# Two-layer encoder trunk on 8 cores: folded group weights, the position transform by channel group, one output projection in the second layer

**Profiler page.** One profiled execution on the slowest core, in us unless ns is written; L12 is line 12 of the kernel. 1 busy time (PEld: TensorE's weight loads), 2 busy tenths in 40 slices (PEclk: granted clock), 3 DMA queues, 4 the chain that ended last, 5 costly groups with the idle time before them and its releaser, 6 DMA issues. The chain is left out here.

```text
span 5100.6 us, 60959 instructions; the slowest of 8 cores (4793.7 to 5100.6 us)
## 1 busy us (share of the span) xinstructions
PE 4279.9 (84%) x19776; PEld 1994.3 (39%) x19776; DVE 2157.0 (42%) x4158; ACT 1427.4 (28%) x2941; POOL 300.4 (6%) x500
## 2 busy tenths in 40 slices
PE   0029999999999999997599999999999955777667
PEld 0014444444444444443244444444444411544443
DVE  1123555544455545546343343333344333355544
ACT  2223222222122222221233343233333223322222
POOL 1100000000000000000000000000000033000000
PEclk9999999888888989998798899888888978888887
DMA  9965556445545545554465566555555487554443
GB/s 318 323 216 161 185 187 201 159 169 168 171 165 173 182 156 188 191 182 145 155 201 192 179 201 198 165 169 171 190 173 174 135 283 258 189 184 175 158 181 124
DMA packets 577505, 955.88 MB, mean 187 GB/s; under 512 B 25136, under 2 KB 418864, under 8 KB 571696
## 3 DMA queue, kind: packets, MB, share of 16 engines
q1 hardware_dynamic: 512432, 735.91, 44.7%
q0 software_dynamic: 64768, 216.07, 11.7%
HBM read 735.86 MB, written 216.01 MB: 187 GB/s over the span
## 5 line engine op out<-in xcount | busy, mean ns | idle before, releaser
L356 PE MATMUL bk<-s_hT,s_ring 128*128 128x512 bf16 x6144 | 1443.5, 402 | 21.1 <-DMA s_ring<-wb_in 18.2
L356 PEld LDWEIGHTS bk<-s_hT,s_ring 128*128 128x128 bf16 x6144 | 627.2, 102 | 835.2 <-issue 392.0
L731 PE MATMUL bk<-s_ringb,s_hTb 128*128 128x512 bf16 x3072 | 757.5, 413 | 2.5 <-ACT s_hTb L782 1.5
L728 PE MATMUL bk<-s_hTb,s_ringb 128*128 128x512 bf16 x2048 | 490.1, 406 | 0.0
L731 PEld LDWEIGHTS bk<-s_ringb,s_hTb 128*128 128x128 bf16 x3072 | 319.8, 104 | 427.4 <-issue 279.7
L380 PE MATMUL bk<-s_ring,s_YT 128*128 128x512 bf16 x2048 | 484.2, 402 | 0.6 <-DVE s_YT L581 0.6
L345 PE MATMUL bk<-s_ident,s_hb 128*128 128x128 bf16 x512 | 45.0, 262 | 363.8 <-DVE s_hb L475 331.8
L728 PEld LDWEIGHTS bk<-s_hTb,s_ringb 128*128 128x128 bf16 x2048 | 210.9, 103 | 276.3 <-issue 148.4
L380 PEld LDWEIGHTS bk<-s_ring,s_YT 128*128 128x128 bf16 x2048 | 209.7, 102 | 272.7 <-issue 129.2
L1133 PE MATMUL bk<-s_MCb,s_Tt 128*128 128x128 bf16 x1024 | 146.0, 369 | 134.0 <-DVE s_YDT L1256 131.1
L760 PE MATMUL bk<-s_Wc,s_YC 128*128 128x512 bf16 x1024 | 253.0, 414 | 0.0
(11 more groups left out here) (131 smaller groups left out, 4343.3 us busy)
## 6 DMA issues: line engine op xcount, KB each, us to landing
s_ring<-wb_in SPq DMA_DIRECT2D x192, 1024.0 KB, 6.9
s_ringb<-wb_in SPq DMA_DIRECT2D x160, 1024.0 KB, 5.5
s_ring<-wb_out SPq DMA_DIRECT2D x64, 1024.0 KB, 6.4
s_wf<-w_in SPq DMA_DIRECT2D x40, 1024.0 KB, 23.4
s_xn<-x SPq DMA_DIRECT2D x16, 2048.0 KB, 11.7
s_xr<-x SPq DMA_DIRECT2D x64, 512.0 KB, 7.0
X<-s_xr POOLq DMA_DIRECT2D x64, 512.0 KB, 6.1
s_xnb<-X SPq DMA_DIRECT2D x16, 2048.0 KB, 11.1
```

What stands on the lines that cost most here:

```text
L356: ins = e.matmul(out=bank(*key)[:], lhsT=sv[:, k, ec * 128:(ec + 1) * 128], rhs=hT[i % 2][:, k, :], start=(k == 0), stop=(k == 7))
L728: ins = e.matmul(out=bank(*key)[:], lhsT=sv[:, k, m * 128:(m + 1) * 128], rhs=h[:, k, :], start=(k == 0), stop=(k == 7))
L731: ins = e.matmul(out=bank(*key)[:], lhsT=h[:, k, m * 128:(m + 1) * 128], rhs=sv[:, k, :], start=(k == 0), stop=(k == 7))
```

**Starting point.**

| what | value |
|---|---|
| device time, median of 3 runs | 4846.9 us (4841.5 to 4893.74) |
| span of the profiled execution, slowest core (core 5) | 5100.6 us |
| span of the profiled execution, core 0 | 4818.3 us |
| mean granted TensorE clock, cores 0 to 3 / 4 to 7, as a share | 0.952 / 0.888 |
| busy on the slowest core: PE, VectorE, ScalarE | 84%, 42%, 28% |
| moved, slowest core | 955.88 MB, 187 GB/s |
| stages on core 0 (from the trace, to some 10 us): cast | 0 to 240 us |
| even layer | 240 to 2350 us |
| odd layer | 2350 to 3810 us |
| DFT over the residue | 3810 to 4060 us |
| rest of the transform, projection, last norm | 4060 to 4818 us |

**Computes.**

```python
def rmsnorm(x, g):
    x32 = x.astype(jnp.float32)
    y = x32 * lax.rsqrt(jnp.mean(x32 * x32, axis=-1, keepdims=True) + EPS)
    return (y * g.astype(jnp.float32)).astype(x.dtype)

def short_conv_mixer(h, gb, gc, w):
    u = gc * h
    s = u.shape[1]
    pad = CONV_K // 2
    up = jnp.pad(u, ((0, 0), (pad, pad), (0, 0)))
    y = up[:, 0:s] * w[0]
    for k in range(1, CONV_K):
        y = y + up[:, k:k + s] * w[k]
    return gb * y

def multiscale_pool_mixer(v, w_grp, scale):
    bsz, s, _ = v.shape
    v32 = v.astype(jnp.float32)
    cs = jnp.concatenate([jnp.zeros((bsz, 1, W_POOL), jnp.float32), jnp.cumsum(v32, axis=1)], axis=1)
    t = np.arange(s)
    outs = []
    for g, win in enumerate(POOL_WINDOWS):
        lo = np.clip(t - win // 2, 0, s)
        hi = np.clip(t + win - win // 2, 0, s)
        cnt = (hi - lo).astype(np.float32)
        csg = cs[:, :, g * POOL_DH:(g + 1) * POOL_DH]
        mean = (csg[:, hi] - csg[:, lo]) / cnt[None, :, None]
        outs.append(mean - v32[:, :, g * POOL_DH:(g + 1) * POOL_DH])
    d = jnp.stack(outs, axis=2)
    y = jnp.einsum('bsgc,gcd->bsgd', d, w_grp.astype(jnp.float32)).reshape(bsz, s, W_POOL)
    return (y * scale.astype(jnp.float32)).astype(v.dtype)

def chunked_sgu(u, v, g_norm, w_s, b_s):
    bsz, s, _ = v.shape
    v32 = v.astype(jnp.float32).reshape(bsz, s // CHUNK, CHUNK, SGU_HEADS, SGU_DH)
    mu = jnp.mean(v32, axis=-1, keepdims=True)
    var = jnp.mean(jnp.square(v32 - mu), axis=-1, keepdims=True)
    vn = (v32 - mu) * lax.rsqrt(var + EPS) * g_norm.astype(jnp.float32).reshape(SGU_HEADS, SGU_DH)
    mix = jnp.einsum('hqp,bnphd->bnqhd', w_s.astype(jnp.float32), vn)
    mix = mix + jnp.transpose(b_s.astype(jnp.float32))[None, None, :, :, None]
    return u * mix.reshape(bsz, s, W_SGU).astype(u.dtype)

def fourier_mixer(f, w_grp):
    bsz, s, _ = f.shape
    f32 = f.astype(jnp.float32).reshape(bsz, s, FNET_GROUPS, FNET_DH)
    spec = jnp.real(jnp.fft.fft2(f32, axes=(1, 3), norm='ortho')).astype(jnp.float32)
    y = jnp.einsum('bsgc,gcd->bsgd', spec, w_grp.astype(jnp.float32))
    return y.reshape(bsz, s, W_FNET).astype(f.dtype)

def even_layer(x, g, w_in, conv_w, pool_w, pool_scale, w_out):
    h = rmsnorm(x, g)
    p = jnp.einsum('bsd,de->bse', h, w_in)
    a_h, a_b, a_c, a_z, b_v, b_z = jnp.split(p, EVEN_SPLITS, axis=-1)
    y_a = short_conv_mixer(a_h, a_b, a_c, conv_w) * jax.nn.silu(a_z)
    y_b = multiscale_pool_mixer(b_v, pool_w, pool_scale) * jax.nn.silu(b_z)
    y = jnp.concatenate([y_a, y_b], axis=-1)
    return x + jnp.einsum('bse,ed->bsd', y, w_out)

def odd_layer(x, g, w_in, sgu_norm_g, sgu_ws, sgu_bs, fnet_w, w_out):
    h = rmsnorm(x, g)
    p = jnp.einsum('bsd,de->bse', h, w_in)
    c_u, c_v, c_z, d_f, d_z = jnp.split(p, ODD_SPLITS, axis=-1)
    y_c = chunked_sgu(c_u, c_v, sgu_norm_g, sgu_ws, sgu_bs) * jax.nn.silu(c_z)
    y_d = fourier_mixer(d_f, fnet_w) * jax.nn.silu(d_z)
    y = jnp.concatenate([y_c, y_d], axis=-1)
    return x + jnp.einsum('bse,ed->bsd', y, w_out)
```

**Change tried.**

- There is no cast stage. In the first block the weight chunks of the input projection are loaded by casting DMAs into the ring, used, and also saved as bf16 for the later blocks. The other weights are cast from DRAM to DRAM during the first blocks.
- The pool's group matrix is folded into the input projection's pool columns (it is linear and commutes with the mean over positions), and the channel DFT of the Fourier mixer into its columns ("fold"; a cosine and a sine half of 128 columns each, by the symmetry of real input). The pool's scale moves into the eviction. The even layer then has no matmuls of its own for the pool; a product of pooled value and gate on VectorE takes their place.
- The even layer's stage also takes the rows of its result two blocks later, normalises and transposes them for the odd layer, stores the transposed block (HT), computes the Fourier input (df) and scatters its rows by an index table (indirect DMA) into Fs, so that one layout serves both kinds of core.
- The transform runs by channel group of 256: DFT over the residue (64 of 128 residues, cosine and sine in one table), a scratch Ts laid out by group, position block, residue, channel, then the second DFT (c) and the mixing matrix (d), result Zs with channels first.
- The odd layer comes last: it reads HT, X1 and Zs, its Fourier gate comes out transposed, one output projection of 16 terms, add, last norm and store.

A count over the new code, in matmuls of 512 columns: 9216 in the even layer's stage (and 1024 of 128 columns), 384 in the transform (and 768 of 128 columns), 6144 in the odd layer (and 512 of 128 columns).

The diff replaces nearly all stages; this is its core, of the new code.

```diff
+    HT = dscr("HT", [NU, 128, 4096], BF16)
+    Fs = dscr("Fs", [NT, D], BF16)
+    Ts = dscr("Ts", [NG * 128 * NB, 256], BF16)
+    Zs = dscr("Zs", [D, NT], BF16)
...
 # even layer's stage: order of the PSUM groups
+            PART1 = (("ah", 0), ("ac", 4))
+            PART2 = (("ah", 1), ("ac", 5))
+            PART3 = (("bv", 8), ("bv", 9), ("bz", 10), ("bz", 11), ("az", 6), ("az", 7), ("ab", 2), ("ab", 3))
...
+            for i in range(NU + 2):
+                if i < NU:
+                    for kind, c in PART1:
+                        in_group(i, kind, c)
+                if i >= 2:
+                    order.extend(("t1", i - 2, r) for r in range(4))
+                if i < NU:
+                    for kind, c in PART2:
+                        in_group(i, kind, c)
+                if i >= 2:
+                    for c in (6, 7):
+                        order.extend(("df", i - 2, c % 2 * 4 + m) for m in range(4))
+                        loads.append(("df", i - 2, c, ("df", i - 2, c % 2 * 4 + 3)))
+                if i < NU:
+                    for kind, c in PART3:
+                        in_group(i, kind, c)
+                if i == 0:
+                    for c in (6, 7):
+                        order.extend(("fd", c, k) for k in range(8))
+                        loads.append(("fd", 0, c, None))
+                if i + 1 < NU:
...
 # TensorE
+                    def fold(name, c, wT, right):
+                        for k in range(8):
+                            reuse(e, name, c, k)
+                            for gg in range(2):
+                                for k2 in range(2):
+                                    m = (c % 2 * 2 + gg) * 2 + k2
+                                    ins = e.matmul(out=bank(name, c, k)[:, gg * 256:(gg + 1) * 256],
+                                                   lhsT=wT[:, m, k * 128:(k + 1) * 128], rhs=right(m),
+                                                   start=(k2 == 0), stop=(k2 == 1))
+                            ins.then_inc(*fill(name, c, k))
...
+                    def df(i, c):
+                        e.wait_ge(*slot_in("df", i, c))
+                        sv = slot("df", i, c)[:].rearrange("p (k e) -> p k e", k=8)
+                        for m in range(4):
+                            key = ("df", i, c % 2 * 4 + m)
+                            reuse(e, *key)
+                            for k in range(8):
+                                ins = e.matmul(out=bank(*key)[:], lhsT=h1T[:, k, m * 128:(m + 1) * 128], rhs=sv[:, k, :],
+                                               start=(k == 0), stop=(k == 7))
+                            ins.then_inc(*fill(*key))
...
+                                e.wait_ge(*evd("t", i, r))
+                            for kind, c in PART1:
+                                inproj(i, kind, c)
+                        if i >= 2:
+                            transposes("t1", i - 2, h1_done)
+                        if i < NU:
+                            for kind, c in PART2:
+                                inproj(i, kind, c)
+                        if i >= 2:
+                            for r in range(4):
+                                e.wait_ge(*evd("t1", i - 2, r))
+                            df(i - 2, 6)
+                            df(i - 2, 7)
+                        if i < NU:
+                            for kind, c in PART3:
+                                inproj(i, kind, c)
+                        if i == 0:
+                            e.wait_ge(wdfT_in, 16)
+                            e.wait_ge(dc_in, 16)
+                            for c in (6, 7):
+                                fold("fd", c, wdfT, lambda m: dcv[:, m % 2, :])
+                        if i + 1 < NU:
+                            transposes("t", i + 1, h_done)
+                        if 1 <= i <= NU:
+                            out(i - 1)
...
 # VectorE
+                    def norm1(i):
+                        statistics(1, SQ1[i])
+                        for r in range(4):
+                            if i + 2 < NU:
+                                e.wait_ge(*full("t", i + 2, r))
+                            elif i:
+                                e.wait_ge(*full("t1", i - 1, r))
+                            e.scalar_tensor_tensor(out=hb[r][:], in0=xr[r][:], scalar=rs[1][:, r:r + 1], in1=g1r[:],
+                                                   op0=ALU.mult, op1=ALU.mult).then_inc(h1_done, 1)
+                        e.memset(ss[1][:], 0.0).then_inc(ss1_zero, 1)
...
+                    def conv(j):
+                        p = j % 2
+                        e.wait_ge(edge_done, min(j + 2, NU))
+                        e.wait_ge(*evd("ab", j, 7))
+                        for ck in range(8):
+                            b = ck % 2
+                            e.wait_ge(t1_done, 8 * j + ck + 1)
+                            e.scalar_tensor_tensor(out=T1[b][:], in0=Ue[p][:, ck, 1:513], scalar=convw[:, ck * 3 + 1:ck * 3 + 2],
+                                                   in1=T1[b][:], op0=ALU.mult, op1=ALU.add).then_inc(*ch.up())
+                            e.wait_ge(*ch.now())
+                            e.scalar_tensor_tensor(out=T1[b][:], in0=Ue[p][:, ck, 2:514], scalar=convw[:, ck * 3 + 2:ck * 3 + 3],
+                                                   in1=T1[b][:], op0=ALU.mult, op1=ALU.add).then_inc(*ch.up())
+                            e.wait_ge(*ch.now())
+                            e.tensor_tensor(out=YG[p][:, ck, :], in0=T1[b][:], in1=YG[p][:, ck, :], op=ALU.mult
+                                            ).then_inc(conv_done, 1)
...
+                            td = TD[ck % 2]
+                            e.tensor_tensor(out=PA[:, 0:527], in0=v[:, 0:527], in1=v[:, 1:528], op=ALU.add).then_inc(*ch.up())
+                            cur, oth, width = PA, PB, 527
+                            for kk in range(1, g + 1):
+                                sh = 1 << kk
+                                width -= sh
+                                e.wait_ge(*ch.now())
+                                e.tensor_tensor(out=oth[:, 0:width], in0=cur[:, 0:width], in1=cur[:, sh:sh + width], op=ALU.add
+                                                ).then_inc(*ch.up())
+                                cur, oth = oth, cur
+                            off = 8 - w // 2
+                            e.wait_ge(*ch.now())
+                            e.scalar_tensor_tensor(out=td[:], in0=cur[:, off:off + 512], scalar=1.0 / w,
+                                                   in1=v[:, 8:520], op0=ALU.mult, op1=ALU.subtract).then_inc(*ch.up())
+                            for kind, c in ends:
+                                c0 = (kind * 4 + g) * 8
...
+                            e.tensor_tensor(out=YG[p][:, 8 + ck, :], in0=td[:], in1=YG[p][:, 8 + ck, :], op=ALU.mult
+                                            ).then_inc(pool_done, 1)
+                    e.memset(ss[1][:], 0.0).then_inc(ss1_zero, 1)
...
 # GpSimd
+                    for w in range(12):
+                        kind, i, c, last = loads[w]
+                        b = w % NRING
+                        if c == 8:
+                            e.dma_start(out=wbvT, in_=w_bvT.rearrange("p (m d) -> p m d", m=8)).then_inc(wbvT_in, 16)
+                            e.dma_start(out=poolw[:], in_=poolw_d).then_inc(poolw_in, 16)
+                        if c in (8, 9):
+                            continue
+                        slot_free(e, w)
+                        e.dma_start(out=ring[b][:].rearrange("p (k e) -> p k e", k=8),
+                                    in_=w_in0[:, c * 512:(c + 1) * 512].rearrange("(k p) e -> p k e", p=128)
+                                    ).then_inc(ring_cast[b], 16)
+                    e.dma_start(out=wdfT, in_=w_dfT.rearrange("p (m d) -> p m d", m=8)).then_inc(wdfT_in, 16)
...
+                    e.dma_start(out=DCb[:], in_=DC_d).then_inc(dc_in, 16)
+                    for q in range(4):
+                        e.dma_start(out=wb_out0[q * 512:(q + 1) * 512, :], in_=w_out0[q * 512:(q + 1) * 512, :]).then_inc(wout0_cast[q], 16)
+                    ncast = 0
+                    for i in range(1, NU + 2):
+                        if i <= 4:
...
+                            for h in range(2):
+                                rows = slice((i - 1) * 256 + h * 128, (i - 1) * 256 + (h + 1) * 128)
+                                for c0, c1 in ((0, 1024), (1024, 2048), (2048, 3072), (4096, 5120)):
+                                    e.dma_start(out=wb_in1[rows, c0:c1], in_=w_in1[rows, c0:c1]).then_inc(cast_out, 16)
+                                    ncast += 1
+                            rows = slice((i - 1) * 512, i * 512)
+                            e.dma_start(out=wb_out1[rows, :], in_=w_out1[rows, :]).then_inc(cast_out, 16)
+                            ncast += 1
+                        if i >= 2:
```

(171 more changed lines are left out.)

1286 lines of the change are left out of this document (559 added, 727 removed).

**Outcome.** Faster: a run takes 12.1% less time than it did.

| | before | after |
|---|---|---|
| device time, median | 4844.2 us (4 runs) | 4262.62 us (4262.21 to 4424.07, 4 runs) |
| ratio after / before | | 0.8786, 95% interval 0.8732 to 0.8839 |
| span of core 0 in the profiled execution | 4818.3 us | 4231.3 us |
| span of the slowest core there | 5100.6 us | 4260.8 us |
| TensorE instructions, slowest core | 19776 | 18176 |

One of the four runs after (4424.07 us) had a lower granted clock on one die; such runs, of any kernel here, are left out of the ratios and of the times measured in the experiments.

What follows compares the result with a forecast made beforehand. The prediction took TensorE to bound the two layers and transfers the transform; 2480 for the first layer, 350 for the transform and 1470 for the second make 4300, plus 30 gives 4330 us, range 4220 to 4500.

Steps and rivals of the forecast that it cites:

- the first stage: Even layer with the first weight casts: matmuls, weight loading, VectorE waits and end without overlap, together 2480 us.
- the transform: Position transform: 76 MB of transfers set its time, matmuls (190 us) and evictions fit beneath; 350 us.
- the odd layer: Second layer: same 384 wide matmuls an iteration, no transposes, final norm replacing input norm in VectorE's row; 1470 us.
- the distance of the slowest core from core 0: Whole kernel: timed runs lie above core 0's span by 30 us.
- Pace: Even layer: 9216 wide and 1024 narrow matmuls at 0.218 us each, 2232 us.
- 80 us of waits for VectorE: Even layer: VectorE finishes conv and pool before draining the gate's banks, and a new product adds about 5 us an iteration.
- Start: First iteration: some 54 MB of weights at 320 GB/s take 170 us, its matmuls need 85; plus 85 us.
- delayed ring loads: Even layer, part of the slower outcome: background casts delay its ring loads; slower had chance 0.03.
- the likeliest case: Whole kernel: the summed forecast of 4330 us; faster by over 1% had chance 0.95.
- Tail: End of the even layer: conv, pool, norm and last transposes without overlap, plus 80 us.
- The loss set for pieces of 512 bytes: Position transform: 34 MB of 76 MB in 512-byte pieces move below 283 GB/s; included in 350 us.
- the strongest way to a slower kernel: Even layer: conv and pool hold banks 25 us an iteration; with slow casts and short pieces some 5080 us; slower 0.03.

**Why the prediction was right in its total, and where its terms missed.**

The forecast was 4330 us, from 2480 for the first stage, 350 for the transform, 1470 for the odd layer and 30 for the distance of the slowest core from core 0. Measured were 4262.6 us, and on core 0 2503, 330 and 1398 us, with 31 us to the timed result.

**The main cause of the gain.** The position transform, with the projection and last norm that hung on it, took 1008 us on core 0 in two stages; the new transform takes 330. Of these 678 us 226 were moved elsewhere and not saved (see below), which leaves 452 of the 587 us by which core 0's span fell. Over the whole kernel the gain has two parts.

- TensorE has less to do. Over the whole kernel it is busy 254 us less (3962 and 3708 us on core 0): one half of the residues and of the mixing matrix by the symmetry of real input, one table where there were two, no transposes of the gate, no pool matmuls. The weight of such work was measured in the new kernel: with the second part of the transform and the mixing matrix issued twice, 157 us more of busy time, the transform stage grew by 143 us and the kernel by 135 (4397 us; 157 by the ratios to the kernel before).
- TensorE stands still 333 us less. Of these 216 are in the transform stages. In the old kernel VectorE's last norm stood between two blocks of the last stage; moved behind the next block's evictions, with the same work, the old kernel took 4731 us, 98 less. Without the second layout of the Fourier input it took 4777, 52 less: its fourth stage moved 271 GB/s before and 260 then, so it was likely bound by bytes, though 42 us of TensorE's work left it as well.

Each of these is a run with one thing changed. Their sum with the pool's (4787 us for the old kernel without the pool matmuls, some 35 less) is about 185 of the 587 us. The halving of the residues was not run in the old kernel, so the share of that part rests on the two traces and on the doubled matmuls. Nor was the cast stage taken out by itself: TensorE did nothing in its 245 us, but the new first stage has only 89 us less of such time than the two old ones together (370 and 459).

**What was moved and not saved.** The projection's second half was 1024 matmuls of 512 columns (wide ones) in the last stage, 226 us busy. It stands in the odd layer now, and the Fourier columns of the input projection, 228 us busy, went from there to the even layer. So 226 of the 462 us of busy time that left the transform stages were paid again in the even layer, which grew by 242. The prediction counted this rightly by counting matmuls for each stage. The first of these rows is of the kernel before, the second of the new one.

```profile
L1150 PE MATMUL bk<-s_Wd,s_YDT 128*128 128x512 bf16 x1024 | 226.0, 382 | 9.3 <-DVE s_YDT L1256 9.3
L406 PE MATMUL bk<-s_ring,s_HF 128*128 128x512 bf16 x1024 | 227.7, 384 | 3.2 <-ACT s_HF L482 3.2
```

**First stage, 2480 predicted, 2503 measured: the sum held, the terms did not.**

- Pace: 10240 matmuls at 0.218 us plus 80 us of waits for VectorE were predicted, 2312 in all. In the steady part (1000 to 2320 us) 6212 matmuls took 1320 us, 0.2125 each with those waits in it, so 10240 of them are 2176. The narrow ones (128 columns) were priced like the wide: 256 wide ones take 55 us in the rows below, 0.217 each, and 32 narrow ones 2 us, or 3.5 behind a wait. By these rows the 9216 wide are some 1995 us, the 1024 narrow some 87 (223 were set for them), and the waits 89.5 us in 14 blocks, which makes 2172 (an estimate). The 80 us were meant as what comes on top of the old 56, and on top came 34. That 0.218 fits the wide ones all the same is chance: it is a mean of the old stage, with its narrow matmuls and its waits in it.

```profile
1000.00:2320.00 1320.00, 1264.17 (x6212) 596.72 (x6211) 683.92 (x1291) 444.07 (x698) 64.61 (x86) 0.98 0.61 200
```

```profile
547.57 1.95 PE L365 MATMUL bk<-s_ident,s_hb 128*128 128x128 bf16 x32
...
602.79 55.42 PE L395 MATMUL bk<-s_hT,s_ring 128*128 128x512 bf16 x256
662.95 3.52 PE L365 MATMUL bk<-s_ident,s_hb 128*128 128x128 bf16 x32 [4.74 <-DVE s_YG L716]
```

- Start: 85 us of excess over the matmuls were predicted, from 54 MB at 320 GB/s (170 us). When the first matmul of block 1 came at 247 us TensorE had been busy 111 us, an excess of 136; 80 of it are one wait for the ring of weight buffers, at the end of block 0 (a block is 512 rows). The 320 GB/s of the old cast stage were not reached: over 0 to 250 us the DMA engines were busy all the time and moved 125 to 224 GB/s. (The profile counts a casting transfer once, here 1024 KB for 2048 KB read, so source bytes and this rate are not to be set against each other.)
- Not in the sum at all: the background casts. Between 250 and 1000 us TensorE waited 66 us for the ring's weights. With the casts begun later and spread over all blocks, the waits fell from 146 to 28 us and the kernel took 4166 us, 97 less (84 by the ratios). The prediction named delayed ring loads among its risks but gave the likeliest case nothing for them.
- Tail: 80 us predicted; in the last 183 us of the stage TensorE was busy 104, so 79 were lost.

Added up with one pace for all: 10368 matmuls (128 of them for folding the weights) at 0.2125 us are 2203 us, where 2312 were forecast with VectorE's waits. Beyond that pace the stage lost 124 us up to 247 us, 87 from there to 1000 and 87 in the tail, 298 in all, where 165 were forecast. That the stage came out within 23 us is luck: too much for narrow matmuls and VectorE's waits stood against too little for the start and nothing for the casts.

**Transform, 350 predicted, 330 measured, for a reason that was half wrong.** The step said that 76 MB of transfers bind the stage and that matmuls and evictions fit beneath them. That holds for the first 86 us, where TensorE is busy 24 us at DMA share 0.90. In the 244 us behind them it is busy 188 at a granted clock of 0.81, and added matmuls lengthened that piece almost one for one. The loss set for pieces of 512 bytes was neither confirmed nor measured by itself. With those of one scratch moved from the stores to the loads, the kernel took 4243 us, no measurable difference, and TensorE waited 3.5 us for the scratch where it had waited 2.6. While that scratch is written and read back, this row of the new kernel shows 309 GB/s at a share of 1.03, where the forecast took 283 from the old stage, at 0.90. So no loss shows there; in the 50 us before it, with the stage's first loads and its tables, it was 187 GB/s at 0.82.

```profile
2550.00:2600.00 50.00, 24.90 (x102) 10.19 (x100) 17.85 (x28) 15.89 (x28) 6.93 (x6) 0.61 1.03 309
```

The Trainium skill, "DMA: Bandwidth & Descriptors", section "Specifications", puts the least transfer for full rate at 512 B. The trace agrees as far as it goes, with these 309 GB/s.

**Odd layer, 1470 predicted, 1398 measured: of the three stages the one that missed most, by 72 us.** The prediction had the old layer's pace, 7168 matmuls in 1460 us, 0.204 each, and did not use it: 6656 at that pace are 1358 us, and the 40 us that remain hold the start, in which TensorE waited 26 us for the ring, and the end. It took the transposes out and put about as much back for the last norm in VectorE's list of work, as if that list set the layer. From 2900 to 4150 us TensorE was busy 1248.9 of 1250 us at a clock of 1.00; VectorE, with 586 us busy, held nothing up.

```profile
2900.00:4150.00 1250.00, 1248.92 (x6113) 578.06 (x6111) 585.65 (x1396) 378.54 (x1314) 32.05 (x60) 1.00 0.54 174
```

**The pool.** The chain of conv and pool on VectorE was named as the strongest way to a slower kernel, at 25 us a block. It cost 6.4 us a block (89.5 in 14), where the old kernel's wait at that place was 4.0 (55.9 in 14). In the old kernel, removing the pool matmuls alone gave some 35 us, since TensorE then waited 44 us for the same VectorE work in front of the output projection, where it had waited 42.

**What to carry to other kernels.**

Count matmuls by stage and by width, and price each width by its own rows: a mean pace already holds waits and narrow matmuls, and both can change. Before saying that matmuls fit beneath transfers, split the stage at the point where its first result is back; behind the fill, the engine with little idle time is the first suspect, whatever the stage's mean DMA share says, and doubling its work tests it. Work that is put "into the background" can hold up the loads that the foreground waits for: here it paid to start the one-time casts behind the first loads and to spread them over the blocks.

**What the runs showed of the hardware that was not expected.**

- A stretch with full DMA engines can move far less than another one. The profile gives 322 GB/s at a share of 0.99 for the old cast stage (plain loads and stores) and these rows for the new kernel's start, with casting loads and casts from DRAM to DRAM:

```profile
100.00:150.00 50.00, 47.36 (x220) 21.27 (x218) 5.66 (x10) 12.30 (x20) 10.34 (x18) 1.00 1.09 197
150.00:200.00 50.00, 11.57 (x96) 9.31 (x96) 5.53 (x8) 8.55 (x12) 0.00 (x0) 0.61 1.00 125
```

  Part of that is how a casting transfer is counted; how much was not measured.
- TensorE's clock after idle stretches made the transform dearer. The granted clock was 0.60 (near the level of 1.2 GHz) in its first 86 us, in which the engine was busy 28% of the time, 0.81 behind that, and 1.00 in the odd layer's steady part. The wide matmuls of the first part had a median of 388 ns and a longest of 634, where 379 is the usual figure; with the transform's matmuls issued twice their median was 586. The Trainium skill, "TensorE: Matmul & The Clock Gate", section "HAM oscillation — how this bites in real kernels", describes the fall to the lower level when the engine waits for loads between short bursts of matmuls, and the trace agrees: in the transform TensorE waited 64.8 us for the loads of its first part, in 8 waits.
